# Windowed attention rebuilt on pairs of heads, with weights split into a high and a low part

## The edit

Every weight unit of the attention is split in place: its unit of the ring then holds the low part, and the unit after it, which no load fills, the high part. So the attention takes 20 places of the ring and loads 10 units. Norm 5 writes split activations. Keys, values, queries and the output projection become three fp32r products each. Keys are made for two key heads at once, and one matmul with a half-swapped identity makes a copy with the two halves of the partitions exchanged. All eight query chunks, two heads each, are made before the loop; the weights of the last four are split after the fourth chunk has been copied. The loop has 8 turns, one for a pair of heads: the two heads' scores lie in opposite halves of the rows, and the two heads' mixing in opposite halves of the columns, with the values stationary, so that the mixed rows come out turned. VectorE divides the weights by their sum before they are transposed. The output's weights are split in the first four turns, and part of the projection runs before the last mixing. The first two weight units and the distances are made in the last steps of the feed-forward before.

The new code (lines of the code before it are shown above; a few small definitions are left out):

```diff
-SPLIT_NORMS = (1, 3, 4, 6)
+SPLIT_NORMS = (1, 3, 4, 5, 6)
...
+        ring_at = nc.sbuf_base - RING * UNIT * 4
+        ring_r = nc.alloc_sbuf_tensor_at("ring_r", [P, RING, UNIT], F32R, offset=ring_at)
...
+        def add_attention():
+            for n, (c, used) in enumerate(((2, (at["v"], 1)), (0, (at["q"], 4)), (1, (at["q"], 8)))):
+                for j in range(2):
+                    at_unit["at", 2 * n + j] = FIRST + len(units)
+                    units.append((4, at_in[:, 4 * j:4 * j + 4, c * 512:(c + 1) * 512], used))
+                    units.append((0, None, used))
+            for u in range(4):
+                at_unit["at", 6 + u] = FIRST + len(units)
+                units.append((2, at_out[:, 2 * u:2 * u + 2, :], (G["ln_in"], 28)))
+                units.append((0, None, (G["ln_in"], 28)))
...
+                if src is None:
+                    sp.sem_inc(landed[n % RING], 16)
+                else:
+                    sp.dma_start(unit_view(n, k), src).then_inc(landed[n % RING], 16)
...
+                if f == 2 and s_ in (NSTEP - 3, NSTEP - 2):
+                    at_split_act(act, s_ - NSTEP + 3)
...
+                if f == 2 and s_ == NSTEP - 4:
+                    at_distances(dve)
+                if f == 2 and s_ in (NSTEP - 3, NSTEP - 2):
+                    at_split_dve(dve, s_ - NSTEP + 3)
...
+        def at_weight(n, k):
+            return [ring_r[:, m % RING, :].rearrange("p (k n) -> p k n", k=k) for m in (AT_U(n) + 1, AT_U(n))]
+        def at_split_act(act, n):
+            here(act, AT_U(n))
+            here(act, AT_U(n) + 1)
+            nc.scalar.activation(ring_r[:, (AT_U(n) + 1) % RING, :], unit(AT_U(n)), ACT.Copy).then_inc(at["whi"], 1)
+        def at_split_dve(dve, n):
+            dve.wait_ge(at["whi"], n + 1)
+            nc.vector.tensor_tensor(ring_r[:, AT_U(n) % RING, :], unit(AT_U(n)),
+                                    ring_r[:, (AT_U(n) + 1) % RING, :].bitcast(F32), ALU.subtract).then_inc(at["wlo"], 1)
...
         def at_pe(pe):
+            n_split = SPLIT_NORMS.index(5)
+            for low in range(2):
+                for g in range(2):
+                    for k in range(KT):
+                        if g == 0 and k % 4 == 0:
+                            if low:
+                                pe.wait_ge(G["ln_lo"], 4 * n_split + 2 * (k // 4) + 2)
+                            else:
+                                pe.wait_ge(G["ln_evac"], 4 * 5 + 3 + k // 4)
+                                pe.wait_ge(at["wlo"], k // 4 + 1)
+                        w_hi, w_lo = at_weight(k // 4, 4)
+                        at_g = slice(g * P, (g + 1) * P)
+                        for w, x in ((w_hi, x_lo),) if low else ((w_hi, x_hi), (w_lo, x_hi)):
+                            i = nc.tensor.matmul(bank[g][:, 0:T], w[:, k % 4, at_g], x[:, k, :],
+                                                 start=(not low and k == 0 and w is w_hi), stop=(low == 1 and k == KT - 1),
+                                                 skip_group_check=True)
+                    if low:
+                        i.then_inc(at["k"], 1)
             for t in range(TT):
                 for k in range(KT):
+                    w_hi, w_lo = at_weight(k // 4, 4)
+                    for j, (x, w) in enumerate(((x_hi, w_hi), (x_hi, w_lo), (x_lo, w_hi))):
+                        i = nc.tensor.matmul(bank[2][:, t * T:(t + 1) * T], x[:, k, t * P:(t + 1) * P], w[:, k % 4, 256:512],
+                                             start=(k == 0 and j == 0), stop=(k == KT - 1 and j == 2))
             i.then_inc(at["v"], 1)
+            pe.wait_ge(at["swap"], 2)
+            pe.wait_ge(at["ka"], 2)
+            ins = nc.tensor.matmul(bank[3][:], swap, ka_T.rearrange("p g t -> p (g t)"), start=True, stop=True)
+            ins.then_inc(at["sw"], 1)
+            def queries(i):
+                if i % 4 == 0:
+                    pe.wait_ge(at["wlo"], 2 * (i // 4) + 4)
+                if i >= 2:
+                    pe.wait_ge(at["qa"], i - 1)
+                for k in range(KT):
+                    w_hi, w_lo = [w[:, k % 4, (i % 4) * P:(i % 4 + 1) * P] for w in at_weight(2 + 2 * (i // 4) + k // 4, 4)]
+                    for n, (w, x) in enumerate(((w_hi, x_hi), (w_lo, x_hi), (w_hi, x_lo))):
+                        ins = nc.tensor.matmul(bank[Q_BANK[i % 2]][:, 0:T], w, x[:, k, :], start=(k == 0 and n == 0),
+                                               stop=(k == KT - 1 and n == 2))
+                ins.then_inc(at["q"], 1)
+            def scores(i):
+                pe.wait_ge(at["qa"], i + 1)
+                if i:
+                    pe.wait_ge(at["bias"], i)
+                else:
+                    pe.wait_ge(at["ks"], 1)
+                for t in range(TT):
                     for j in range(2):
+                        r0 = j * HD
+                        ins = nc.tensor.matmul(bank[4 + j][:, t * T:(t + 1) * T], q_pair[r0:r0 + HD, i, t * P:(t + 1) * P],
+                                               (ks_T if (j + i // 2) % 2 else ka_T)[r0:r0 + HD, i // 4, :],
+                                               start=True, stop=True)
+                ins.then_inc(at["s"], 1)
+            def turn(i):
+                pe.wait_ge(at["pn"], i + 1)
+                if i:
+                    pe.wait_ge(at["pt"], 2 * i)
+                for j in range(2):
+                    for s_ in range(TT):
+                        for t in range(TT):
+                            ins = nc.tensor.transpose(bank[6 + j][:, s_ * T + t * P:s_ * T + t * P + P],
+                                                      pr[i % NPR][:, j, t, s_ * P:(s_ + 1) * P], ident[:])
+                    ins.then_inc(at["tr"], 1)
+            def mix(i):
+                pe.wait_ge(at["pt"], 2 * i + 2)
+                if i == 0:
+                    pe.wait_ge(at["va"], 1)
+                if i >= 2:
+                    pe.wait_ge(at["ylo"], i - 1)
                 for s_ in range(TT):
+                    for j in range(2):
+                        g = i // 2
+                        ins = nc.tensor.matmul(bank[Y_BANK[i % 2]][j * HD:(j + 1) * HD, 0:T], va_t[:, s_, g * HD:(g + 1) * HD],
+                                               pa_T[i % 2][:, j, s_, :], start=(s_ == 0), stop=(s_ == 1), skip_group_check=True)
+                ins.then_inc(at["o"], 1)
+            def project(t, hf, chunks):
+                for c in chunks:
+                    w_hi, w_lo = at_weight(6 + c // 2, 2)
+                    for n, (y, w) in enumerate(((y_hi, w_hi), (y_hi, w_lo), (y_lo, w_hi))):
+                        ins = nc.tensor.matmul(bank[2 * t + hf][:], y[:, c, t * P:(t + 1) * P],
+                                               w[:, c % 2, hf * HALF:(hf + 1) * HALF], start=(c == 0 and n == 0),
+                                               stop=(c == KT - 1 and n == 2), skip_group_check=True)
+                if chunks[-1] == KT - 1:
+                    ins.then_inc(G["ln_in"], 1)
+            for i in range(PAIRS):
+                queries(i)
+            for i in range(2):
+                scores(i)
+            for i in range(PAIRS):
+                if i + 2 < PAIRS:
+                    scores(i + 2)
+                turn(i)
+                if i == PAIRS - 1:
+                    pe.wait_ge(at["wlo"], 10)
+                    pe.wait_ge(at["ylo"], PAIRS - 1)
+                    project(0, 0, range(KT - 1))
+                mix(i)
+            project(0, 1, range(KT - 1))
+            pe.wait_ge(at["ylo"], PAIRS)
+            project(0, 0, (KT - 1,))
+            project(0, 1, (KT - 1,))
+            project(1, 0, range(KT))
+            project(1, 1, range(KT))
+        def at_act(act):
+            for n in (2, 3):
+                at_split_act(act, n)
+            for g in range(2):
+                act.wait_ge(at["k"], g + 1)
+                nc.scalar.activation(ka_T[:, g, :], bank[g][:, 0:T], ACT.Copy).then_inc(at["ka"], 1)
+            act.wait_ge(at["sw"], 1)
+            nc.scalar.activation(ks_T, bank[3][:].rearrange("p (g t) -> p g t", g=2), ACT.Copy).then_inc(at["ks"], 1)
+            def query(i):
+                act.wait_ge(at["q"], i + 1)
+                nc.scalar.activation(q_pair[:, i, :], bank[Q_BANK[i % 2]][:, 0:T], ACT.Copy).then_inc(at["qa"], 1)
+            def exps(i):
+                act.wait_ge(at["nm"], i + 1)
+                for j in range(2):
                     for t in range(TT):
+                        nc.scalar.activation(pr[i % NPR][:, j, t, :], pr[i % NPR][:, j, t, :], ACT.Exp, scale=HD ** -0.5,
+                                             bias=a_nm[:, i, j, t:t + 1], accum_out=a_sum[:, i, j, t:t + 1])
+                act.wait_ge(at["ds"], i + 1)
+                nc.scalar.activation(a_ds[:, i], a_ds[:, i], ACT.Exp).then_inc(at["p"], 1)
+            def turned_rows(i):
+                for j in range(2):
+                    act.wait_ge(at["tr"], 2 * i + j + 1)
```

(203 more changed lines are left out.)

12 lines of the change are left out of this document (removed).

## What the kernel has to compute

```python
def window_attention(x, w_in, sink, w_out):
    B, S, _ = x.shape                      # S = 256, x is 256 x 1024
    p = x @ w_in                           # 1024 x 1536: 16 query, 4 key, 4 value heads of 64
    ...
    s = jnp.einsum('bnqkgd,bnskd->bnkgqs', q, kw).astype(jnp.float32) * (HEAD_DIM ** -0.5)
    ...
    s = s - slopes[:, :, None, None] * dist
    s = jnp.where(valid[None, :, None, None], s, MASK_VALUE)
    m = jnp.maximum(jnp.max(s, axis=-1, keepdims=True), sink_l)
    pe = jnp.exp(s - m)
    attn = pe / (jnp.sum(pe, axis=-1, keepdims=True) + jnp.exp(sink_l - m))
    o = jnp.einsum('bnkgqs,bnskd->bnqkgd', attn, vw.astype(jnp.float32)).reshape(B, S, nq)
    return o.astype(x.dtype) @ w_out

def second_block(x, ...):
    for l in range(DEPTH_2):
        x = layer_norm_2(ALPHA_2 * x + 0.5 * swiglu(...), ...)
        y = mlstm_mixer(...) if l % N_MIXERS == 0 else window_attention(...)
        x = layer_norm_2(ALPHA_2 * x + y, ...)
        x = layer_norm_2(ALPHA_2 * x + 0.5 * swiglu(...), ...)
    return x
```

## Baseline

| what | value |
|---|---|
| time, median of 3 runs | 1816.28 us (1814.36 to 1816.37) |
| the profiled execution, its own time | 1813.29 us |
| its span | 1811.6 us, mean granted TensorE clock 0.954 |
| TensorE matmul busy | 1698.3 us (94%) |
| TensorE weight load busy (beside the matmuls) | 1223.8 us (68%) |
| VectorE busy | 715.1 us (39%) |
| ScalarE busy | 446.4 us (25%) |
| share of the chain that ended last | PE 73%, DMA 15%, DVE 8% |

### Profiler output for the unedited kernel

One profiled execution on the slowest core, in us unless ns is written; L12 is line 12 of the kernel. 1 busy time (PEld: TensorE's weight loads), 2 busy tenths in 40 slices (PEclk: granted clock), 3 DMA queues, 4 the chain that ended last, 5 costly groups with the idle time before them and its releaser, 6 DMA issues.

```text
span 1811.6 us, 21717 instructions
## 1 busy us (share of the span) xinstructions
PE 1698.3 (94%) x9124; PEld 1223.8 (68%) x9124; DVE 715.1 (39%) x991; ACT 446.4 (25%) x511; POOL 61.7 (3%) x104
## 2 busy tenths in 40 slices
PE   8996899999999989999998799999999999999998
PEld 7744333333333328999864479998999877769997
DVE  1675211111111126444313654446544513345455
ACT  1341100000000013433101134433434203324332
POOL 2000000000000000000100000000000000000000
PEclk9997999999999999999899799999999996599999
DMA  7606499999999998555134065554655431046500
GB/s 203 216 24 255 163 421 422 422 422 422 422 421 422 422 392 307 184 186 186 46 139 139 24 236 193 177 192 155 210 186 185 140 106 58 1 161 233 187 23 24
DMA packets 162701, 395.22 MB, mean 218 GB/s; under 512 B 10914, under 2 KB 111392, under 8 KB 138064
## 3 DMA queue, kind: packets, MB, share of 16 engines
q1 hardware_dynamic: 159904, 385.67, 57.0%
q0 software_dynamic: 2736, 8.68, 1.4%
HBM read 393.28 MB, written 1.05 MB: 218 GB/s over the span
## 4 chain that ended last, share of the span: by engine, by line
PE 73%; DMA 15%; DVE 8%; issue 2%; SPq 2%; ACT 1%; POOL 1%; POOLq 0%; DVEq 0%; ACTq 0%
PE bank L1234 27%; DMA ring<-in_moe_w_dram 14%; PE bank L1247 11%; PE bank L823 4%; PE bank L836 4%; PE bank L586 3%; PE bank L1439 3%; PE bank L1365 3%; PE bank L852 2%; PE bank L639 2%; PE bank L1350 2%; PE bank L1655 2%; SPq L280 2%; PE bank L1643 2%; PE bank L1681 1%
## 5 line engine op out<-in xcount | busy, mean ns | idle before, releaser
L823 PE MATMUL bank<-ring,arena 128*64 128x512 f32 x1024 | 259.7, 602 | 25.0 <-DMA ring<-in_moe_w_dram 20.8
L823 PEld LDWEIGHTS bank<-ring,arena 128*64 128x64 f32 x1024 | 102.6, 137 | 158.5 <-issue 73.9
L1234 PE MATMUL bank<-x_hi,split_u_hi 128*128 128x256 f32 x688 | 194.9, 283 | 0.0
L1234 PE MATMUL bank<-x_lo,split_u_hi 128*128 128x256 f32 x688 | 194.7, 283 | 0.0
L1234 PE MATMUL bank<-x_hi,split_u_lo 128*128 128x256 f32 x688 | 194.7, 283 | 0.0
L1234 PE MATMUL bank<-x_lo,split_g_hi 128*128 128x256 f32 x656 | 185.6, 283 | 0.0
L1234 PE MATMUL bank<-x_hi,split_g_lo 128*128 128x256 f32 x656 | 185.6, 283 | 0.0
L1234 PE MATMUL bank<-x_hi,split_g_hi 128*128 128x256 f32 x656 | 185.6, 283 | 0.0
L1160 DVE TENSOR_TENSOR split_g_lo<-ring,split_g_hi 128x2048 fp32r<-128x2048 f32 x47 | 107.7, 2292 | 138.0 <-ACT split_g_hi L1154 138.0
L1014 DVE SCALAR_TENSOR_TENSOR arena<-arena,work 128x256 f32<-128x256 f32 x32 | 15.4, 480 | 311.3 <-PE bank L852 311.3
L1160 DVE TENSOR_TENSOR split_u_lo<-ring,split_u_hi 128x2048 fp32r<-128x2048 f32 x45 | 103.1, 2292 | 75.7 <-ACT split_u_hi L1154 75.7
(11 more groups left out here) (319 smaller groups left out, 2371.3 us busy)
## 6 DMA issues: line engine op xcount, KB each, us to landing
ring<-in_moe_w_dram SPq DMA_DIRECT2D x192, 1024.0 KB, 12.1
ring<-in_ffn_w_in_dram SPq DMA_DIRECT2D x88, 1024.0 KB, 5.1
ring<-in_ffn_w_out_dram SPq DMA_DIRECT2D x44, 1024.0 KB, 5.0
ring<-in_ml_w_in_dram SPq DMA_DIRECT2D x12, 1024.0 KB, 5.0
ring<-in_rec_w_in_dram SPq DMA_DIRECT2D x10, 1024.0 KB, 11.3
ring<-in_at_w_in_dram SPq DMA_DIRECT2D x6, 1024.0 KB, 5.1
ring<-in_rec_w_out_dram SPq DMA_DIRECT2D x5, 1024.0 KB, 13.6
gb_row<-in_ln_g_dram POOLq DMA_DIRECT2D x8, 512.0 KB, 7.6
```

Of the source, the lines that this page charges most:

```text
L823: i = nc.tensor.matmul(bank[4 + p][64 * j:64 * j + 64, :], xe[p][:, k, :], unit_view(n, 4)[:, k % 4, :], start=(k == 0), stop=(k == KT - 1))
L1234: i = nc.tensor.matmul(up_bank(kind, s_)[:, m * T:(m + 1) * T], w, xp_[b][:, k, :], start=(k == 0 and j == 0), stop=(k == KT - 1 and j == 2))
```

## On the chip

Change in run time: -1.6%.

The changed kernel takes 1786.7 us (median of 4 runs, 1786.02 to 1788.71) beside 1815.43 us before, a ratio of 0.9844 with a 95% interval of 0.9827 to 0.9861. The span of the profiled execution falls from 1811.6 to 1784.2 us, by 27.4 us.

A forecast was written before the change was run, and what follows sets the result against it. The prediction took TensorE to set the attention's end, at half clock in the loop over heads. Gains of 8 us before the loop, 11.5 in it and 9 in the projection, given as 27 to 28, made 1789 us, range 1771 to 1806.

The forecast's parts named there:

- 8 us up to the first scores: First key matmul to first scores: 42.5 us in place of 50.4, a gain of 8.
- 11.5 in the loop: Loop over heads with the transposes behind it: 68 us in place of 79.5, a gain of 11.5.
- 9 in the projection: Output projection: 18 us in place of 27.5, a gain of 9.
- The split products: Projections: a split product costs 0.120 us at 256 columns, 0.228 at 512; keys and values 11.5 us, queries 23, output 21.9.
- The pause before the fifth query chunk: Queries: TensorE waits some 7 us while two copies and two subtractions split the second half of the query weights.
- 10 us to fill: Loop over heads: 10 us to fill, counted in its 68 us.
- 7.2 us a pair: Loop over heads: about 7.2 us for each pair of heads, with the clock still at half.
- the step by which TensorE and VectorE, nearly level, set a pair's time: Loop: TensorE needs some 6 to 7 us a pair, VectorE about 5.5 plus 2.29 in four pairs, nearly level.
- The 2.29 us that the forecast charged for a split: Loop: VectorE needs 2.29 us more in four of the pairs, the time of one subtraction.
- Some 4 us of it were to hide in the loop: Output projection: some 4 us of its 21.9 us of long products hide in the loop, leaving 18 us.

## Afterwards

### Why the prediction was right

The forecast was 1789 us in a range of 1771 to 1806; the kernel takes 1786.7 us, 28.7 less than before (1815.43). It was added up from gains of 8 us up to the first scores, 11.5 in the loop and 9 in the projection (28.5, where it says 27 to 28). In the span these were 6.2, 15.8 and 5.4: the direction and the main causes were right, and that the sum is so close is partly luck, as the misses cancel.

**The main cause** is that TensorE, which set the end of the attention, has less to do there. The largest part is the loop over the heads, 79.5 us before and 63.7 after (without 4.8 us of the projection that run ahead of the last mixing), 15.8 of the 27.4 us by which the span fell. In it two heads' scores and mixings run side by side in opposite halves of the array, at the same half clock as before. Lines of the chain of waits before the change (values, queries, one head's scores, transposes and mixing in the loop, the transposes behind it):

```profile
1467.78 7.10 PE bank L1634 x32
1474.88 27.63 PE bank L1643 x128
...
1507.66 2.00 PE bank L1655 x4
1509.66 1.04 PE bank L1669 x4
1510.70 1.60 PE bank L1681 x8
...
1578.35 3.61 PE bank L1426 x16
```

Before, TensorE took 9.3 us for two heads (twice 2.00 for scores, 1.04 for transposes and 1.60 for mixing) without a pause; after, it is busy 6.04 us in a turn for a pair and no longer sets the turn. With the same operations ordered so that other work stands between the two heads, three of the turns were TensorE's again at 10.66 us and the kernel took 1796.5 us, 9.8 more. Another 4.5 us of the loop's gain is what stood behind the last mixing before, the division and the 3.61 us of transposes (1577.45 to 1581.97): the mixed rows now come out turned.

The other part is the products ahead of the loop and behind it. Three fp32r products cost less than one float32 product, 0.36 us in place of 0.43 at 256 columns: values went from 7.10 us to 5.76, the projection from 27.48 to 22.07, and the queries from 27.63 to 23.02 in the run in which their weights were split early. Keys gained most, from 15.68 us to 5.74, but mainly not by the split: each key head was made twice before, once for either half of the partitions, and now two heads come from one product, with 0.86 us for the exchanged copy. At the float32 price of the values, which are as many products, keys made once would take some 7.1 us (an estimate from the 7.10 us line), so the split saves them some 1.4 us. No run puts the float32 products back alone; their share is read from these lines.

**The split products, forecast right.** 0.120 us for 256 columns and 0.228 for 512 gave 11.5 us for keys and values, 23 for the queries and 21.9 for the projection. Measured were 11.50, 25.11 (11.52 + 13.59) and 22.07.

**The pause before the fifth query chunk, forecast right, its consequence missed.** Some 7 us were expected and 6.8 measured, but the granted clock also fell, from 1.00 in the four chunks ahead of it to a mean of 0.84 in the four behind it, and these took 13.59 us in place of 11.52. With these weights split three chunks earlier the pause and the slow chunks both went, and the kernel took 1778.3 us, 8.4 less.

**The loop, near in the sum and wrong in what sets it.** 10 us to fill and 7.2 us a pair made 68 us, and from the first scores to the last mixing 68.5 were measured, 4.8 of them projection. But the step by which TensorE and VectorE, nearly level, set a pair's time fell. Turns with a split of a weight unit take 9.38 us, the first one without it 5.70, and neither engine is full in them: TensorE is busy 6.04 and VectorE 7.08 of 9.4 us. A turn is a chain: bias and maximum on VectorE, exponentials and copies on ScalarE, and back to VectorE. VectorE's next bias is queued behind a subtraction that waits for ScalarE. The 2.29 us that the forecast charged for a split was only VectorE's half; ScalarE's 1.81 us stand in the chain too. Of the 9.38, 3.68 are the split. That turns of 9.38 and of 5.70 us make nearly the sum of eight at 7.2 is luck. With the four splits taken ahead of the loop the turns took 5.70 us and the kernel 1773.1 us, 13.6 less.

**The projection, a small miss that cancelled.** Some 4 us of it were to hide in the loop. Nothing hid: 4.79 us ran between the last transposes and the last mixing, in the chain. The loop without them was 63.7 us, 4 less than forecast, and the projection 22.1, 4 more than its 18.

**Where the rest of the gain went.** TensorE's busy time fell by 53.2 us and the span by 27.4. Most of the difference is two new waits: 6.8 us in the pause, and in the loop TensorE's idle time rose from 4 us to 22 (windows of 79.5 and 67.4 us with 75.25 and 45.32 us busy). Making all queries ahead of the loop leaves these waits empty: with four chunks moved into the long turns, a turn grew from 9.38 to 9.64 us only, the first one by more, and the kernel took 1777.6 us, 9.1 less.

### What to carry to other kernels

When TensorE's share of a loop is cut, look for the chain of hand-offs that sets a turn next, and count every engine's part of a job that is put into it: a split costs the chain its ScalarE copy and its VectorE subtraction, here 3.68 us a turn, while the same work ahead of the loop was free (44.27 us from the first key product to the first scores, beside 44.25). Look also at what an engine is given to do ahead of the next link of the chain: VectorE's next bias had its scores at 1527.34 us and began at 1533.08, behind a subtraction that waited for ScalarE. Taking that subtraction out of the loop is what was measured; putting the bias ahead of it was not tried. Where TensorE waits in a loop, independent products belong there rather than in a run ahead of it.

### What the runs showed that was not expected

The order of two heads' products that follow each other directly did not matter: at the lower clock eight records on two halves of the rows take 2.08 us when they alternate and when all of one half come first, and the kernel took 1787.5 us with the second order. What undid the overlap was other work between them: then the four records of one head alone took 2.00 us.

The granted clock does not simply follow how busy TensorE looks. The loop before ran at 0.50 with TensorE busy 20.00 of 20.00 us; the loop with other work between a pair's two heads and the weight splits ahead of it ran at 1.00 with 10.97 of 12.90 us busy; with the same order and the splits in the loop it ran, in its last three such turns, at 0.50 with 29.89 of 31.90. What lifts or lowers it between these was not settled, and no run here isolates it. It mattered: with the heads kept apart a turn took 10.66 us at 0.50 and 6.40 at 1.00.
